# Gate rows of the mLSTM heads made in the stage of the recurrent mixers, beside the first unit's projection

### What is the reference?

```python
def rec_mixer(h, segments, S_a, C_b, n_b, m_b, w_in, b_gates, lb, g_a, g_b):
    f32 = jnp.float32
    B_, T, _ = h.shape
    qa, fa, ia, ga, qb, kb, vb, ob, gt = split_cols(h @ w_in, REC_COLS)

    def heads(a, H):
        return a.reshape(B_, T, H, -1).astype(f32)

    lbh = lb.reshape(H_A, DK_A)
    f = lbh + (1.0 - lbh) * jax.nn.sigmoid(heads(fa, H_A))
    logf_a, k_a = jnp.log(f), 1.0 - f
    q_a = heads(qa, H_A) * DK_A ** -0.5
    v_a = heads(ia, H_A)
    q_b = heads(qb, H_B)
    k_b = heads(kb, H_B) * DK_B ** -0.5
    v_b = heads(vb, H_B)
    gt = gt.astype(f32).reshape(B_, T, 2, H_B) + b_gates.astype(f32)
    ig, lf = gt[:, :, 0], jax.nn.log_sigmoid(gt[:, :, 1])
    S, C, n, m = S_a.astype(f32), C_b.astype(f32), n_b.astype(f32), m_b.astype(f32)
    outs_a, outs_b = [], []
    t0 = 0
    for length, chunk in segments:
        sl = slice(t0, t0 + length)
        S, oa = hgrn2_segment(q_a[:, sl], k_a[:, sl], v_a[:, sl], logf_a[:, sl], S, chunk)
        C, n, m, obb = mlstm_segment(q_b[:, sl], k_b[:, sl], v_b[:, sl], ig[:, sl], lf[:, sl], C, n, m, chunk)
        outs_a.append(oa)
        outs_b.append(obb)
        t0 += length
    y_a = rms_norm(jnp.concatenate(outs_a, axis=1), g_a) * jax.nn.silu(heads(ga, H_A))
    y_b = rms_norm(jnp.concatenate(outs_b, axis=1), g_b) * jax.nn.sigmoid(heads(ob, H_B))
    y = jnp.concatenate([y_a.reshape(B_, T, -1), y_b.reshape(B_, T, -1)], axis=-1).astype(h.dtype)
    return y, S, C, n, m

# in mlstm_segment, per chunk; ic, fc are the gates
        b = jnp.cumsum(fc, axis=-1)
        dmat = jnp.where(causal, b[..., :, None] - b[..., None, :] + ic[..., None, :], -jnp.inf)
        inter = b + m[..., None]
        mt = jnp.maximum(inter, dmat.max(axis=-1))
        w = jnp.exp(dmat - mt[..., None]) * jnp.einsum('bhtd,bhsd->bhts', qc, kc)
        wi = jnp.exp(inter - mt)
```

### What was edited?

The stage of the gate rows is gone. Its operations stand in `recurrent_mixers`, in the same order on VectorE, between the memset of `vg` and the other memsets. ScalarE's share is put between the first six bank releases of unit 0, and the transposes follow the eleventh group of its projection. The rows live in slices of the mixers' own buffers, and the gate products' banks are later the mixers' score and update banks. Weights are the first load of the stage, and TensorE's wait for the memsets is gone. The body of VectorE's `gate_rows` is the old one.

```diff
 norm_rows:
-                    mm = pe.matmul(gates[:, c, 0:tw], wg[:, k, :], ...)
+                    mm = pe.matmul(gates[0:GF + H, c, 0:tw], wg[:, k, :], ...)
 build:
-        gates = gate_mem.enter_context(nc.psum_tensor("gates", [GF + H, len(CH), 512], F32))
+        gates = gate_mem.enter_context(nc.psum_tensor("gates", [P, len(CH), 512], F32))
...
-            gate_rows(nc, rc, consts, gates, ...)
-            gate_mem.close()
-            recurrent_mixers(nc, rc, h_t, mix_t, ...)
+            recurrent_mixers(nc, rc, consts, gates, ..., h_t, mix_t, ...)
+        gate_mem.close()
 recurrent_mixers, buffers:
+        bg = sb("bg", [H, 2])
+        m0s = sb("m0s", [H, DB])
+        lg = sb("lg", [P, 2, H])
+        lgx = sb("lgx", [P, 6, H])
+        fr, ta, te, ir = dd[0:H, 0, :], dd[0:H, 1, :], xx[0:H, 0, :], xx[0:H, 1, :]
+        im, lf, lfm, br = b_t[0:H, :], e1[0:H, :], in_rows(kh), in_rows(sq)
+        mr, mp = in_rows(at), in_rows(o_sb)
+        cs = [q_t[0:H, 1, :], k_t[0:H, 1, :], in_rows(s_pr)]
-        ps_a = psum("psa", [P, 2, 4, P])
+        ps_a = gates[:, 0:2].rearrange("p g (j t) -> p g j t", t=P)
-        ps_u = psum("psu", [P, 512])
+        ps_u = gates[:, 2]
         ps_o = psum("pso", [P, 512])
+        ps_c = ps_o[:, 0:NT * 3 * H].rearrange("p (m k h) -> p m k h", k=3, h=H)
 sync:
-            sp.dma_start(gno[:], g_norms.partition_broadcast(P)).then_inc(g_in, 16)
             load_w(0, 0)
+            for dst, src in ((m0s[:], m0), (lg[:], lb_logits)):
+                sp.dma_start(dst, src).then_inc(loaded, 16)
+            ...sp.dma_start(bg[:], ...).then_inc(loaded, 16)
             load_w(0, 1)
+            for dst, src in consts:
+                sp.dma_start(dst, src).then_inc(consts_in, 16)
+            sp.dma_start(gno[:], g_norms.partition_broadcast(P)).then_inc(g_in, 16)
             load_states(0)
+            sp.wait_ge(cols_ready, 1)
+            ...the two stores to m_out, from mr...
             load_w(1, 0)
 tensor:
+            def turn_cols():
+                pe.wait_ge(cols_ready, 2)
+                pe.wait_ge(rows_exp, 2)
+                ...the 27 transposes into ps_c...
-            pe.wait_ge(init, 1)
             for i in range(NG):
                 project(0, i, lambda: None)
+                if i == 10:
+                    turn_cols()
 scalar:
+            act.wait_ge(loaded, 48)
+            for c, (t0, tw) in enumerate(CH):
+                nc.scalar.activation(fr[:, t0:t0 + tw], gates[GF:GF + H, c, 0:tw], ACT.Identity, bias=bg[:, 1:2]).then_inc(f_out, 1)
+            act.wait_ge(lb_sub, 1)
+            nc.scalar.activation(lgx[:, 1:3, :], lg[:], ACT.Exp).then_inc(lb_exp, 1)
+            evacuate(0, 0)
+            act.wait_ge(abs_done, 1)
+            link(nc.scalar.activation(te, ta, ACT.Exp, scale=-1.0))
+            nc.scalar.activation(ta, te, ACT.Ln, bias=1.0).then_inc(ln_done, 1)
+            for i in range(1, 5):
+                evacuate(0, i)
+            act.wait_ge(expo_ready, 1)
+            nc.scalar.activation(rows[:, 1, :], mp, ACT.Exp).then_inc(rows_exp, 1)
+            evacuate(0, 5)
+            act.wait_ge(cols_ready, 2)
+            link(nc.scalar.activation(cs[1], cs[1], ACT.Exp))
+            link(nc.scalar.activation(cs[2], mr, ACT.Exp, scale=-1.0))
+            nc.scalar.activation(te[:, 0:1], ta[:, 0:1], ACT.Copy).then_inc(rows_exp, 1)
             act.wait_ge(init, 1)
-            for i in range(NG):
+            for i in range(6, NG):
                 evacuate(0, i)
+            act.wait_ge(init, 2)
 vector:
             link(nc.vector.memset(vg[:], 0.0))
-            link(nc.vector.memset(vg[:, :, :, P:P + 1], 1.0))
+            nc.vector.memset(vg[:, :, :, P:P + 1], 1.0).then_inc(init, 1)
+            dve.wait_ge(init, 1)
+            gate_rows()
+            dve.wait_ge(stored, 32)
             link(nc.vector.memset(at[:], 0.0))
             link(nc.vector.memset(o_sb[:], 0.0))
             nc.vector.memset(s_pr[:, 0, :], 0.0).then_inc(init, 1)
-            dve.wait_ge(init, 1)
+            dve.wait_ge(init, 2)
```

More of the change, by code:

```diff
@@ L155, in gate_products @@
                 for k in range(KD):
-                    mm = pe.matmul(gates[:, c, 0:tw], wg[:, k, :], h_t[:, k, t0:t0 + tw], start=(k == 0), stop=(k == KD - 1))
+                    mm = pe.matmul(gates[0:GF + H, c, 0:tw], wg[:, k, :], h_t[:, k, t0:t0 + tw], start=(k == 0), stop=(k == KD - 1))
                 mm.then_inc(gates_done, 1)
@@ L559, in level_width @@
     return (NT - 1) * P if b >= 16 else (TP if b >= 4 else T)
[L562 to L694, removed]
-            nc.vector.tensor_tensor(mp[:], mp[:], rows[:, 0, :], ALU.add).then_inc(expo_ready, 1)
-            link(nc.vector.tensor_tensor(cs[:, 0, :], ir[:], br[:], ALU.subtract))
-            ra = rows[:, 0, :]
-            nb = NT - 1
-            link(nc.vector.tensor_tensor(cs[:, 1, 0:nb * P].rearrange("h (m t) -> h m t", t=P),
-                                         cs[:, 0, 0:nb * P].rearrange("h (m t) -> h m t", t=P),
-                                         ra[:, P - 1:nb * P:P].unsqueeze(2).to_broadcast([H, nb, P]), ALU.add))
-            link(nc.vector.tensor_tensor(cs[:, 1, nb * P:TP], cs[:, 0, nb * P:TP],
-                                         ra[:, TP - 1:TP].to_broadcast([H, PTAIL]), ALU.add))
-            nc.vector.tensor_tensor(cs[:, 1, TP:T].rearrange("h (b t) -> h b t", t=DT),
-                                    cs[:, 0, TP:T].rearrange("h (b t) -> h b t", t=DT),
-                                    ra[:, TP + DT - 1:T:DT].unsqueeze(2).to_broadcast([H, DB, DT]), ALU.add).then_inc(cols_ready, 1)
-            dve.wait_ge(cols_done, 1)
-            link(nc.vector.memset(cols[:], 1.0))
-            link(nc.vector.tensor_copy(cols[:, 0:nb, :, :], ps_c[:, 0:nb, :, :]))
-            link(nc.vector.tensor_copy(cols[0:LAST, nb, :, :], ps_c[0:LAST, nb, :, :]))
@@ L714, in recurrent_mixers @@
-def recurrent_mixers(nc, const, h_t, mix_t, w_units, states_a, states_b, rows, cols, lb, one_lb,
-                     g_norms, new_a, new_b):
+def recurrent_mixers(nc, const, consts, gates, b_gates, m0, lb_logits, m_out, h_t, mix_t, w_units, states_a, states_b,
+                     rows, cols, lb, one_lb, g_norms, new_a, new_b):
     ident = const["ident"]
@@ L758, in recurrent_mixers, with in_rows @@
         row_mask, col_mask, reset, sel4 = const["row_mask"], const["col_mask"], const["reset"], const["sel4"]
+        def in_rows(x):
+            return x[0:H].rearrange("h a b -> h (a b)")[:, 0:T]
+        bg = sb("bg", [H, 2])
[6 more added lines that the diff above has]
+        cs = [q_t[0:H, 1, :], k_t[0:H, 1, :], in_rows(s_pr)]
         ps_p = psum("psp", [P, 2, 512])
-        ps_a = psum("psa", [P, 2, 4, P])
+        ps_a = gates[:, 0:2].rearrange("p g (j t) -> p g j t", t=P)
         ps_at = psum("psat", [LAST, 512])
         ps_t = psum("pst", [P, 4, P])
-        ps_u = psum("psu", [P, 512])
+        ps_u = gates[:, 2]
         ps_o = psum("pso", [P, 512])
+        ps_c = ps_o[:, 0:NT * 3 * H].rearrange("p (m k h) -> p m k h", k=3, h=H)
         w_in = [sem("w_in0"), sem("w_in1")]
@@ L780, in recurrent_mixers @@
         g_ready = sem("g_ready")
+        consts_in, loaded, f_out, abs_done, ln_done = (sem(x) for x in ("consts_in", "loaded", "f_out", "abs_done", "ln_done"))
+        expo_ready, rows_exp, cols_ready, cols_done = (
+            sem(x) for x in ("expo_ready", "rows_exp", "cols_ready", "cols_done"))
+        lb_sub, lb_exp, stored = (sem(x) for x in ("lb_sub", "lb_exp", "stored"))
         ctx.callback(retire, sems, used)
@@ L816, in _ @@
             load_w(0, 0)
+            for dst, src in ((m0s[:], m0), (lg[:], lb_logits)):
+                sp.dma_start(dst, src).then_inc(loaded, 16)
+            with nc.allow_non_contiguous_dma(reason="eight gate biases"):
+                sp.dma_start(bg[:], b_gates.rearrange("(two h) -> h two", two=2)).then_inc(loaded, 16)
             load_w(0, 1)
+            for dst, src in consts:
+                sp.dma_start(dst, src).then_inc(consts_in, 16)
+            sp.dma_start(gno[:], g_norms.partition_broadcast(P)).then_inc(g_in, 16)
             load_states(0)
+            sp.wait_ge(cols_ready, 1)
+            with nc.allow_non_contiguous_dma(reason="36 stabilisers"):
+                sp.dma_start(m_out[:, 0:1], mr[:, TP - 1:TP]).then_inc(stored, 16)
+                sp.dma_start(m_out[:, 1:1 + DB], mr[:, TP + DT - 1:T:DT]).then_inc(stored, 16)
             load_w(1, 0)
@@ L968, in turn_y @@
                     t.then_inc(yt_done, 1)
-            pe.wait_ge(init, 1)
+            def turn_cols():
+                pe.wait_ge(cols_ready, 2)
+                pe.wait_ge(rows_exp, 2)
+                for m in range(NT):
+                    r = rows_of(m)
+                    for kind in range(3):
+                        t = pe.transpose(ps_c[0:r, m, kind, :], cs[kind][:, m * P:m * P + r], ident[0:H, 0:H])
+                t.then_inc(cols_done, 1)
```

(68 more changed lines are left out.)

### Where does the old version spend its time?

How to read it: one execution, slowest core, us unless ns; L and a number is a source line. 1 busy time by engine, 2 the same in 40 slices (tenths; PEclk the granted TensorE clock), 3 DMA queues, 4 the chain that set the end, 5 groups by cost and what they waited for, 6 DMA issues and landing times. The chain is left out here.

```text
span 3765.6 us, 51615 instructions
## 1 busy us (share of the span) xinstructions
PE 3332.4 (88%) x18042; PEld 2764.4 (73%) x18042; DVE 1916.9 (51%) x3381; ACT 1136.9 (30%) x2044; POOL 961.4 (26%) x922
## 2 busy tenths in 40 slices
PE   4988999986989999999799876776869899999998
PEld 2767776655789999888687733533548799999886
DVE  4255452223755555344444666879816655554343
ACT  3222222222511111143322246763535211111332
POOL 0000000001344444333111222121334344443342
PEclk7999999987999999999899876877989899999999
DMA  2101111102511111255312114475336211111454
GB/s 92 34 24 35 35 35 35 35 12 79 172 47 45 45 45 46 78 162 159 119 43 68 34 40 133 150 263 171 108 94 199 70 46 47 46 45 47 145 173 127
DMA packets 156851, 318.38 MB, mean 85 GB/s; under 512 B 24757, under 2 KB 77030, under 8 KB 156666
## 3 DMA queue, kind: packets, MB, share of 16 engines
q1 hardware_dynamic: 132218, 261.22, 22.1%
q0 software_dynamic: 16384, 44.06, 3.7%
q10 hardware_dynamic: 8064, 10.77, 0.9%
HBM read 287.49 MB, written 28.47 MB: 84 GB/s over the span
## 5 line engine op out<-in xcount | busy, mean ns | idle before, releaser
L226 PE MATMUL ps_up<-h,up_w 128*128 128x384 f32 (+1 forms) x6336 | 1042.5, 327 | 16.3 <-POOL up_w L1388 15.7
L226 PEld LDWEIGHTS ps_up<-h,up_w 128*128 128x128 f32 x6336 | 1039.2, 189 | 17.6 <-issue 17.4
L1386 POOL TENSOR_TENSOR up_w<-up_w,f_one 128x1024 fp32r<-128x1024 f32 x84 | 201.2, 2395 | 545.2 <-PE ps_up L226 536.0
L57 PE MATMUL d_psy<-d_w,d_l 128*128 128x512 f32 x780 | 304.0, 390 | 0.0
L59 PE MATMUL d_psy<-d_w,d_l 128*128 128x512 f32 x780 | 303.5, 389 | 0.0
L58 PE MATMUL d_psy<-d_w,d_l 128*128 128x512 f32 x780 | 303.5, 389 | 0.0
L846 PE MATMUL r_psp<-h_t,r_w 128*128 128x384 f32 (+1 forms) x768 | 257.4, 492 | 29.9 <-ACT r_q L1034 20.5
L850 PE MATMUL r_psp<-r_w,h_t 128*128 128x256 f32 (+1 forms) x1152 | 265.8, 384 | 0.0
L419 POOL CAST r_l<-mix_t 128x384 fp32r<-128x384 f32 (+1 forms) x24 | 14.9, 620 | 954.8 <-issue 904.9
L846 PEld LDWEIGHTS r_psp<-h_t,r_w 128*128 128x128 f32 x768 | 150.2, 200 | 122.9 <-ACT r_q L1034 22.4
L850 PEld LDWEIGHTS r_psp<-r_w,h_t 128*128 128x128 f32 (+1 forms) x1152 | 205.5, 183 | 36.9 <-issue 0.3
(11 more groups left out here) (482 smaller groups left out, 5674.8 us busy)
## 6 DMA issues: line engine op xcount, KB each, us to landing
up_w<-in_w_up SPq DMA_DIRECT2D x88, 512.0 KB, 3.5
down_stage<-in_w_down SPq DMA_DIRECT2D x68, 512.0 KB, 3.6
d_w<-in_w_down SPq DMA_DIRECT2D x64, 512.0 KB, 3.6
r_w<-in_w_rec SPq DMA_DIRECT2D x16, 1024.0 KB, 5.9
a_ring<-in_pool_ck POOLq DMA_DIRECT2D x64, 256.0 KB, 4.8
a_ring<-in_pool_ck SPq DMA_DIRECT2D x64, 256.0 KB, 4.7
a_ring<-in_pool_cv SPq DMA_DIRECT2D x64, 256.0 KB, 4.7
a_ring<-in_pool_cv POOLq DMA_DIRECT2D x64, 256.0 KB, 4.9
```

The lines of the kernel that those rows point to most:

```text
L57: pe.matmul(out, lhs[0], rhs[0], start=first, stop=False)
L226: mm = pe.matmul(out, w2[:, two, i // 2, k, :], h[i % 2][:, k], start=(n == 0), stop=(n == PARTS - 1))
L1386: nc.gpsimd.tensor_tensor(w2[:, two, 0], w_sb[:], one[:].unsqueeze(1).to_broadcast([P, KD, P]), ALU.mult).then_inc(high_done, 1)
```

### How long did it take before?

| | |
|---|---|
| median of 3 runs | 3,759.98 us |
| lowest, highest | 3,754.41, 3,763.87 us |
| the profiled execution | 3,767.34 us |
| its span | 3,765.6 us |
| mean granted TensorE clock | 0.925 |
| TensorE matmul busy | 3,332.4 us (88%) |
| VectorE busy | 1,916.9 us (51%) |
| ScalarE busy | 1,136.9 us (30%) |

### Faster or slower?

| | before | after |
|---|---|---|
| median, four runs each | 3,759.93 us | 3,730.22 us |
| lowest, highest | 3,754.41, 3,763.87 us | 3,725.28, 3,732.77 us |
| the profiled execution, its span | 3,767.34, 3,765.6 us | 3,729.89, 3,728.2 us |
| unit 0's first product starts | 87.36 us | 52.20 us |
| unit 1's first product starts | 150.16 us | 115.94 us |

The account below looks back on a forecast made before the run. Before the change, a chain of small gate operations bounds, then TensorE in the projection; afterwards both run together. The sum 34.4 - 2.8 = about 31.5 us off gave 3,728.5 us, range 3,717 to 3,740 us.

Parts of the forecast that it names:

- The start of the first product: First unit's projection: weights issued at about 46.2 us land in 6.4, so it starts at about 53 us, 34 earlier.
- The transposes: 27 small TensorE transposes of the gate rows move inside the first unit's projection and cost up to 2.8 us there.
- The clock: TensorE at the projection's start: no new cost, 0.54 in the first 6 us, then 1.00; idle beforehand in both kernels.
- The rival in which the clock stays low through the whole projection: Interleaved gate operations stall TensorE, so 60 us of projection take 120; about 3,786 us; slower in any way had chance 0.03.
- The chain: Gate operations, 29 us, some 8 us later, done near 90 us, ahead of the transposes at about 102: hidden behind the projection.
- should only shift: Later stages start from barriers or from TensorE, so they were expected to move earlier without losing any of the gain.

Follow-up runs that it names:

- second profiled execution of the changed kernel: The changed kernel run once more with no edit: 3,732.14 us against 3,758.43 for the kernel before, ratio 0.9931.
- second pair of profiles: Changed kernel and kernel before, each profiled once more with no edit: medians 3,732.14 against 3,758.43 us; the kernel before's profiled execution took 3,766.05 us.

### Why was the prediction right, and where a step of it missed?

The prediction had 3,728.5 us, from a first unit's projection that starts 34 us earlier and transposes that cost 2.8 us inside it. The kernel took 3,730.22 us, 29.7 us less than before. That it came within 2 us is partly luck: two errors, of 2.7 and 4.5 us, point opposite ways.

- **The cause is the overlap.** The first unit's projection used to wait for the whole gate chain; now it runs beside it, and its first product starts at 52.20 us instead of 87.36. With the merged stage and the early weights kept, but the gate rows worked through ahead of the projection, it started at 81.14 us and the kernel took 3,763.47 us: all of the gain was gone, and against the 3,732.14 us of the changed kernel beside it the overlap alone is worth 31 us. With two stages kept and only the memset wait and the load order changed, it started at 84.67 us and the kernel took 3,760.97 us. With the overlap kept and the weights issued last instead of first, 21 us of the gain stayed (3,737.6 us).
- **The start of the first product** was put at 53 us, from an issue at 46.2 and a landing time of 6.4; it came at 52.20, worth 35.2 us instead of 34.4.
- **The transposes** were charged at 2.8 us, their length before, when the granted clock was 0.50. Inside the projection, at 1.00, they took 1.7 us (100.14 to 101.80).
- **The clock** was held to be no new cost, which holds. In the first profile the six groups ahead of the seventh took 30.6 us (52.20 to 82.78) instead of 31.5, as the clock was back at 1.00 within 4 us of the projection's start, not 6 (0.56 in the first 4 us, 1.00 after). In the second profiled execution of the changed kernel they took 31.7, so this part is scatter. The Trainium skill's page "TensorE: Matmul & The Clock Gate", section "What's actually happening", says that the default is throttled and activity releases it; the trace of the kernel before agrees (0.50, which is 1.2 GHz, from 50 to 87 us, where TensorE was busy for 2.81 of 37 us; 1.00, which is 2.4 GHz, from 93 us on, with its products running since 87.36). The rival in which the clock stays low through the whole projection, at 3,786 us, did not occur: it was 1.00 from 60 to 100 us with the gate operations alongside.
- **The chain was held to be hidden, done near 90 us.** ScalarE's last gate operation ended at 85.7 us, 10.7 us later than in the kernel before, where some 8 were allowed for, and VectorE waited 23.5 us for the transposes. The chain is not far from the path: with one of its operations, a scan, repeated so that it was 9.5 us longer, a bank was released late and the projection lost 1.4 us. The ScalarE table load of 1.28 us fell in this stretch (at 79.39 us) at no cost to TensorE, busy for all of the 40 us from 60 to 100. "ScalarE: Activation LUTs" of the Trainium skill, section "What ACT_TABLE_LOAD costs", gives about 1,283 ns for it; the trace agrees.
- **The step that missed is that later stages "should only shift".** By the start of the second unit's first product the stage gave 34.2 us (35.2 for the start, 0.9 for the clock, less 1.9 in the second half for the transposes and the change to them and back), and 32.1 us in a second pair of profiles; the medians moved by 29.7 and 26.3 us. The sum came out right because the stage was undersized by 2.7 us and the later loss, 4 to 6 us, was left out. The medians' intervals (24 to 34 and 20 to 32 us) end at about what the stage gave, so they alone do not prove the loss; the traces show where it lies. In all five traces of kernels with the gate rows in the mixers' stage, TensorE's clock stays at 0.50 for 17.1 us at the start of the attention stage, 2,000 us later and in code that no edit touched, instead of 10.2 us, and 2.5 to 3.1 us go there. In the stage behind attention the clock rises 2 to 4 us later, and 2.4 to 3.3 us go between 2,820 and 3,000 us. Ahead of the first place, the issue of one small load took 0.82 to 0.92 us in these five traces and 0.33 in the three of kernels with two stages, and the attention stage's first product came 0.4 to 0.9 us later; whether that triggers it was not tried. What stays open: the kernel with two stages, without the memset wait and with the weights first, has neither loss, begins its second unit 2.5 to 3.3 us sooner than the kernel before, and still had a median 4 us higher (ratio 1.001, interval 0.9998 to 1.0022, so this may be no difference). After the second unit's first product, the rest of the span was between 3,608 and 3,618 us in eight traces, in no order of the edits, so a few microseconds of one execution say little.

### What carries over to other kernels?

Look for a stretch in which the bound engine stands idle through a chain of small operations whose result is needed much later; starting the bound engine's next work beside it was worth the chain's whole length here (a chain of 29 us; 28.9 us of the first product's start and 31 us of the time), while loading earlier or dropping a memset wait alone moved the start by 2 to 3 us, with no gain in the time that could be measured. Give the chain's pieces places between the bank releases such that each is ready before ScalarE comes to it, and check how much each such wait has to spare: here ScalarE's three waits had 2.0, 3.8 and 4.8 us (the second one's input was ready at 75.6 us and taken up at 79.4). And do not compare only two spans: a gain read at the end of the stage was 34 us, between spans 37 us, and between medians 30 and 26 us.

### What did the runs show of the hardware that had not been expected?

A change in the first 160 us altered TensorE's granted clock 2,000 us later, the same way in all five traces of four kernels: 17.1 us at 0.50 instead of 10.2 us. Its first product there came 0.4 to 0.9 us later, behind an issue of one small load that took 0.82 to 0.92 us instead of 0.33, and 10 products ran instead of 13 in the 10 us before the clock rose in the other kernels. In the next 6.4 to 6.8 us 18 products went through, against 24. A second place followed some 650 us on, with 7 products against 12 in 2.5 us.
